# Making the modulation vectors inside the short convolution and the query/key norm

## The diff under test

Phase "mod" is removed. Its twelve tiles are made in two other phases, the first four in "conv" and the other eight in a new phase "qk", which also does the work of "b2_tables", "qk_norm" and "qk_rope". A tile now is the stationary operand, in 4 x 8 blocks of 128x128, and the two silu columns (128x2) are the moving one, so the columns come out of TensorE without a turn: 32 f32 matmuls per tile in place of 8 and 4 small ones. The weight tiles go through a ring of three buffers. The bias and the conditions come in as rows and are turned once. In "conv" the tiles' matmuls are all that TensorE does beyond that turn, and VectorE writes the convolution's result into its place where a transfer did so. In "qk" the 32 blocks of the eight tiles are spread over ten units (a half of 512 tokens of one of five row groups), between each unit's sum matmul and the rotation matmul of the unit before. The logarithm now reads the sums from PSUM on ScalarE, where VectorE first scaled them.

```diff
-def short_conv_phase(nc, name, n_pairs, src, gate_before, gate_after, w, b, left, out):
...
+MOD_STEPS = (4, 8)
+
+
+def modulation_block(nc, acc, w, silu, b):
+
+    for c in range(KD):
+        mm = nc.tensor.matmul(acc, w[:, c, b * P:(b + 1) * P], silu[:, :, c], start=(c == 0), stop=(c == KD - 1))
+    return mm
+
+def conv_modulation_phase(nc, name, ident, u, gate_before, gate_after, taps_w, taps_b, y, c_rows, b_mod, w_mod, silu, bias, cols, n_steps):
+
+
+    w_view = w_mod.rearrange("(c p) n -> p c n", p=P)
+    NB, RING = b_mod.shape[1] // P, 3
...
+        w = [ph.sb(f"w{s}", [P, KD, HALF]) for s in range(RING)]
+        turned = ph.ps("turned", [P, NB + 2 * KD])
+        made = [ph.ps(f"made{n}", [P, 4, 2]) for n in range(n_steps)]
...
+        @block.sync
+        def _(sp):
+            def load_w(n):
+                if n >= RING:
+                    sp.wait_ge(made_ready, n - RING + 1)
+                sp.dma_start(w[n % RING][:, :, :], w_view[:, :, n * HALF:(n + 1) * HALF]).then_inc(w_loaded[n % RING], 16)
+
+            def load_chunk(s):
+                for dst, src in ((z[s][:, 2:], u(s)), (before[s][:, :], gate_before(s)), (after[s][:, :], gate_after(s))):
+                    sp.dma_start(dst, src).then_inc(loaded[s], 16)
+
+            sp.dma_start(vec_rows[0:NB, :], b_mod[0].rearrange("(c p) -> c p", p=P)).then_inc(vec_loaded, 16)
+            for r in range(2):
+                sp.dma_start(vec_rows[NB + r * KD:NB + (r + 1) * KD, :], c_rows[r].rearrange("(c p) -> c p", p=P)).then_inc(vec_loaded, 16)
+            load_w(0)
+            load_chunk(0)
             for i in range(3):
-                sp.dma_start(taps[:, :, i], w[i].rearrange("(c p) -> p c", p=P),
+                sp.dma_start(taps[:, :, i], taps_w[i].rearrange("(c p) -> p c", p=P),
                              allow_slow_non_contiguous=True).then_inc(coef_loaded, 16)
...
+            load_columns(sp, taps_bias[:, :], taps_b, coef_loaded)
+            load_w(1)
+            load_chunk(1)
+            for n in range(2, n_steps):
+                load_w(n)
+
+        @block.tensor
+        def _(pe):
+            pe.wait_ge(vec_loaded, 48)
+            nc.tensor.transpose(turned[:, :], vec_rows[:, :], ident[0:NB + 2 * KD, 0:NB + 2 * KD]).then_inc(vec_turned, 1)
+            pe.wait_ge(silu_ready, 1)
+            for n in range(n_steps):
+                pe.wait_ge(w_loaded[n % RING], 16 * (n // RING + 1))
+                for b in range(4):
+                    mm = modulation_block(nc, made[n][:, b, :], w[n % RING], silu, b)
+                mm.then_inc(made_ready, 1)
+
+        @block.scalar
+        def _(act):
+            act.wait_ge(vec_turned, 1)
+            nc.scalar.activation(sig[:, :], turned[:, NB:], ACT.Sigmoid).then_inc(sig_ready, 1)
 
         @block.vector
         def _(dve):
+            tt, stt = nc.vector.tensor_tensor, nc.vector.scalar_tensor_tensor
...
+            dve.wait_ge(sig_ready, 1)
+            tt(silu[:, :, :].rearrange("p r c -> p (r c)"), sig[:, :], turned[:, NB:], ALU.mult).then_inc(silu_ready, 1)
+            nc.vector.tensor_copy(bias[:, :], turned[:, 0:NB]).then_inc(bias_ready, 1)
+            dve.wait_ge(padded, 2)
+            dve.wait_ge(coef_loaded, 64)
             for s in range(2):
...
+                dve.wait_ge(loaded[s], 48)
+                link(tt(z[s][:, 2:], z[s][:, 2:], before[s][:, :], ALU.mult))
+                link(nc.vector.tensor_scalar(acc[s][:, :], z[s][:, 0:T], taps[:, s, 0:1], taps_bias[:, s:s + 1], ALU.mult, ALU.add))
+                for n in (1, 2):
+                    link(stt(out=acc[s][:, :], in0=z[s][:, n:n + T], scalar=taps[:, s, n:n + 1], in1=acc[s][:, :], op0=ALU.mult, op1=ALU.add))
+                link(tt(y[:, s, :], acc[s][:, :], after[s][:, :], ALU.mult))
+            dve.wait_ge(bias_ready, 1)
+            for n in range(n_steps):
+                dve.wait_ge(made_ready, n + 1)
+                tt(cols[:, 4 * n:4 * n + 4, :], made[n][:, :, :],
+                   bias[:, 4 * n:4 * n + 4].rearrange("p (b o) -> p b o", o=1).to_broadcast([P, 4, 2]), ALU.add).then_inc(cols_ready, 1)
+            dve.wait_ge(cols_ready, n_steps)
+
+def query_key_phase(nc, name, block_ones, rot, src_rows, q_gain, k_gain, cos_d, sin_d, dst_rows, copies, w_mod, silu, bias, cols, first, n_steps):
+
+
+    NQ = len(src_rows)
+    NU, RING = 2 * NQ, 3
+    w_view = w_mod.rearrange("(c p) n -> p c n", p=P)
+    blocks = [(n, b) for n in range(n_steps) for b in range(4)]
+    part = lambda j, k: blocks[len(blocks) * (2 * j + k) // (2 * NU):len(blocks) * (2 * j + k + 1) // (2 * NU)]
+    last_unit = [next(j for j in range(NU) for k in range(2) if (n, 3) in part(j, k)) for n in range(n_steps)]
+    with Phase(nc, name) as ph:
...
+            load_x(0)
+            for g, v in enumerate((q_gain, k_gain)):
+                for b in range(2):
+                    sp.dma_start(gains[64 * b:64 * b + 64, g:g + 1], v.rearrange("(p o) -> p o", o=1)).then_inc(gains_loaded, 16)
+            load_w(0)
+            sp.dma_start(cos[:, :], cos_d).then_inc(tables_loaded, 16)
+            sp.dma_start(sin[:, :], sin_d).then_inc(tables_loaded, 16)
+            for n in range(1, NQ):
+                load_x(n)
+                if n in (1, 3):
+                    load_w(1 + n // 2)
+            for dst, src in copies:
+                sp.dma_start(dst, src).then_inc(copied, 16)
+            for n in range(3, n_steps):
+                load_w(n)
+            for n in range(NQ):
+                sp.wait_ge(out_ready, 2 * n + 2)
+                sp.dma_start(dst_rows[n], out[n][:, :]).then_inc(stored, 16)
+            sp.wait_ge(copied, 16 * len(copies))
+            sp.wait_ge(stored, 16 * NQ)
...
+        @block.tensor
+        def _(pe):
+            def modulation(todo):
+                for n, b in todo:
+                    if b == 0:
+                        pe.wait_ge(w_loaded[n % RING], 16 * (n // RING + 1))
+                        if n >= 2:
+                            pe.wait_ge(cols_ready, n - 1)
+                    mm = modulation_block(nc, made[n % 2][:, b, :], w[n % RING], silu, b)
+                    if b == 3:
+                        mm.then_inc(made_ready, 1)
+
+            def rotate(j):
+                pe.wait_ge(scaled, j + 1)
+                if j >= 2:
+                    pe.wait_ge(sin_ready, j - 1)
+                nc.tensor.matmul(moved[j % 2][:, :], rot[:, :], xn[j % 2][:, :], start=True, stop=True).then_inc(moved_ready, 1)
+
+            for j in range(NU):
+                pe.wait_ge(square_ready, j + 1)
+                if j >= 2:
+                    pe.wait_ge(log_ready, j - 1)
+                nc.tensor.matmul(sums[j % 2][:, :], block_ones[:, :], square[j % 2][:, :], start=True, stop=True).then_inc(sums_ready, 1)
+                modulation(part(j, 0))
+                if j >= 1:
+                    rotate(j - 1)
+                modulation(part(j, 1))
+            rotate(NU - 1)
...
+            def finish(n):
+                dve.wait_ge(made_ready, n + 1)
+                c0 = 4 * (first + n)
+                tt(cols[:, c0:c0 + 4, :], made[n % 2][:, :, :],
+                   bias[:, c0:c0 + 4].rearrange("p (b o) -> p b o", o=1).to_broadcast([P, 4, 2]), ALU.add).then_inc(cols_ready, 1)
...
-def mod_phase(nc, name, ident, c_rows, w_mod, b_mod, cols):
...
-                    for c in range(KD):
-                        mm = nc.tensor.matmul(acc[s][:, :], silu[:, c, :], w_sb[s][:, c, :], start=(c == 0), stop=(c == KD - 1))
-                    mm.then_inc(acc_ready[s], 1)
...
-        at = lambda row0: (lambda c: p[ds(c * P + row0, P), :])
-        short_conv_phase(nc, "conv", 1, at(U1), at(C1), at(B1), A["conv_w"][0], A["conv_b"][0], 2,
-                         lambda c: y[:, ds(c + SB_W // P, 1), :])
+        at = lambda row0: (lambda c: p[row0 + c * P:row0 + (c + 1) * P, :])
+        conv_modulation_phase(nc, "conv", ident, lambda c: at(U1)(c), lambda c: at(C1)(c), lambda c: at(B1)(c), A["conv_w"][0], A["conv_b"][0],
+                              y[:, SB_W // P:SB_W // P + 2, :], [A["c_2"][0], A["c_ctx_2"]], A["b_mod_2"], A["w_mod_2"][0],
+                              M["silu"], M["bias"], M["cols"], MOD_STEPS[0])
...
-    with Phase(nc, "b2") as b2:
-        cols = b2.sb("cols", [P, 6 * KD, 2])
-        mod_phase(nc, "mod", ident, [A["c_2"][0], A["c_ctx_2"]], A["w_mod_2"][0], A["b_mod_2"], cols)
+    with Phase(nc, "b2"):
+        cols = M["cols"]
...
-        with Phase(nc, "b2q") as m:
-            qk, rope_cos, rope_sin = m.sb("qk", [P, 5, T]), m.sb("cos", [P, T]), m.sb("sin", [P, T])
-            load_phase(nc, "b2_tables", [(rope_cos[:, :], A["grid_cos"]), (rope_sin[:, :], A["grid_sin"]),
-                                         (vx[:, 0:T], p[V2:V2 + P, :]), (vx[:, T:T + N_CTX], pc[P:2 * P, :])])
-            norm_phase(nc, "qk_norm", block_ones, qk, qk, [([n], 64) for n in range(5)],
```

(154 more changed lines are left out.)

## The computation

```python
def first_block(...):
    ...
    y_conv = b_c * _causal_depthwise_conv(c_c * u_c, conv_w[l], conv_b[l])
    ...
    x = x + (y * jax.nn.silu(gate)) @ w_out[l]

def qk_heads(u, n_heads, gain, rope):
    b, n, _ = u.shape
    u = rms_norm(u.reshape(b, n, n_heads, HEAD_DIM), gain)
    if rope is not None:
        u = apply_rope(u, rope[0], rope[1])
    return u

def second_block(...):
    sc = jax.nn.silu(c)
    scc = jax.nn.silu(c_ctx)
    ...
        mx = (sc @ w_mod[l] + b_mod[l])[:, None, :]
        mc = scc @ w_mod[l] + b_mod[l]
        sh1, sc1, g1, sh2, sc2, g2 = jnp.split(mx, 6, axis=-1)
        csh1, csc1, cg1, csh2, csc2, cg2 = jnp.split(mc, 6, axis=-1)
        hc = modulate(rms_norm(ctx, norm1_g[l]), csh1, csc1)
        ...
        hx = modulate(rms_norm(x, norm1_g[l]), sh1, sc1)
        yx, _, _ = mixer_sublayer(hx, kc, vc, rope, ...)
        x = x + g1 * yx
        h2 = modulate(rms_norm(x, norm2_g[l]), sh2, sc2)
        x = x + g2 * expert_choice_moe(h2, ...)
```

## The kernel as it stood

| | |
|---|---|
| time, median of 3 runs | 4822.7 us (4816.3 to 4823.88) |
| profiled execution: time, span | 4812.0 us, 4810.1 us |
| mean granted TensorE clock | 0.897 of full speed |
| PE busy | 3956.5 us (82%) |
| weight loads (PEld) busy | 3124.2 us (65%) |
| VectorE busy | 2735.6 us (57%) |
| ScalarE busy | 1976.4 us (41%) |
| DMA | 768.37 MB, mean 160 GB/s |

### Its profile

How to read it: one execution, slowest core, us unless ns; L and a number is a source line. 1 busy time by engine, 2 the same in 40 slices (tenths; PEclk the granted TensorE clock), 3 DMA queues, 4 the chain that set the end, 5 groups by cost and what they waited for, 6 DMA issues and landing times. The chain is left out here.

```text
span 4810.1 us, 51648 instructions
## 1 busy us (share of the span) xinstructions
PE 3956.5 (82%) x18534; PEld 3124.2 (65%) x18534; DVE 2735.6 (57%) x3196; ACT 1976.4 (41%) x2670; POOL 470.4 (10%) x349
## 2 busy tenths in 40 slices
PE   7995756959997797698948999999996997474489
PEld 5884535427885576386746888888885785353477
DVE  4124756132112676675566999999996322445952
ACT  2113543031112465324315777777774112354323
POOL 1000012015000121200000011000100400000010
PEclk8997878979998899799958999999997998787789
DMA  3223122422222201416318999999995222424241
GB/s 94 96 87 89 49 86 60 158 92 79 96 96 80 58 24 37 163 72 206 101 71 341 401 383 380 382 393 381 382 381 187 78 93 95 157 76 120 54 143 67
DMA packets 437325, 768.37 MB, mean 160 GB/s; under 512 B 104895, under 2 KB 260799, under 8 KB 436024
## 3 DMA queue, kind: packets, MB, share of 16 engines
q1 hardware_dynamic: 406760, 686.74, 40.8%
q10 hardware_dynamic: 25808, 62.92, 3.4%
q0 software_dynamic: 4608, 16.78, 1.3%
HBM read 644.85 MB, written 115.87 MB: 158 GB/s over the span
## 5 line engine op out<-in xcount | busy, mean ns | idle before, releaser
L71 PE MATMUL b_in_acc<-b_in_acts_hi,b_in_w_hi 128*128 128x512 f32 (+1 forms) x1456 | 580.4, 399 | 48.4 <-POOL b_in_acts_lo L749 20.6
L72 PE MATMUL b_in_acc<-b_in_acts_lo,b_in_w_hi 128*128 128x512 f32 (+1 forms) x1456 | 573.7, 394 | 0.0
L73 PE MATMUL b_in_acc<-b_in_acts_hi,b_in_w_lo 128*128 128x512 f32 (+1 forms) x1456 | 573.4, 394 | 0.0
L3354 DVE TENSOR_TENSOR experts_w_lo<-top_xT,experts_w_hi 128x2048 fp32r<-128x2048 f32 x192 | 437.4, 2290 | 62.7 <-ACT experts_w_hi L3299 62.7
L66 DVE CAST b_in_w_hi<-b_in_w 128x1024 fp32r<-128x1024 f32 (+1 forms) x91 | 68.0, 750 | 702.0 <-PE b_in_acc L73 702.0
L3354 DVE TENSOR_TENSOR experts_w_lo<-experts_ring,experts_w_hi 128x2048 fp32r<-128x2048 f32 x192 | 435.8, 2288 | 31.8 <-ACT experts_w_hi L3299 29.6
L559 ACT ACTIVATE b_in_out<-b_in_acc 128x512 f32<-128x512 f32 (+1 forms) x182 | 108.9, 599 | 810.8 <-PE b_in_acc L73 808.7
L3299 ACT ACTIVATE experts_w_hi<-top_xT 128x2048 fp32r<-128x2048 f32 x192 | 367.5, 1919 | 126.9 <-PE experts_gate L73 74.8
L3299 ACT ACTIVATE experts_w_hi<-experts_ring 128x2048 fp32r<-128x2048 f32 x192 | 367.7, 1921 | 115.0 <-PE experts_up L73 65.0
L71 PEld LDWEIGHTS b_in_acc<-b_in_acts_hi,b_in_w_hi 128*128 128x128 f32 (+1 forms) x1456 | 275.6, 189 | 129.3 <-POOL b_in_acts_lo L749 34.8
L73 PEld LDWEIGHTS b_in_acc<-b_in_acts_hi,b_in_w_lo 128*128 128x128 f32 (+1 forms) x1456 | 276.6, 190 | 59.1
(11 more groups left out here) (677 smaller groups left out, 8656.4 us busy)
## 6 DMA issues: line engine op xcount, KB each, us to landing
experts_ring<-in_w_gate SPq DMA_DIRECT2D x128, 1024.0 KB, 7.4
top_xT<-in_w_up SPq DMA_DIRECT2D x128, 1024.0 KB, 9.9
experts_ring<-in_w_down SPq DMA_DIRECT2D x64, 1024.0 KB, 9.6
top_xT<-in_w_down SPq DMA_DIRECT2D x64, 1024.0 KB, 9.3
b_in_w<-in_w_in SPq DMA_DIRECT2D x90, 512.0 KB, 3.9
proj<-b_in_out ACTq DMA_DIRECT2D x90, 512.0 KB, 2.7
mod_w<-in_w_mod SPq DMA_DIRECT2D x12, 2048.0 KB
x_spill<-top_xT SPq DMA_DIRECT2D x3, 4096.0 KB, 14.0
```

The costliest lines, as they stand in the source:

```text
L71: nc.tensor.matmul(out, w_hi, x_hi, start=start, stop=False)
L72: nc.tensor.matmul(out, w_hi, x_lo, start=False, stop=False)
L73: return nc.tensor.matmul(out, w_lo, x_hi, start=False, stop=stop)
L3354: nc.vector.tensor_tensor(w_lo[n % HIS][:, :, :], ring[n % RING], w_hi[n % HIS][:, :, :].bitcast(F32), ALU.subtract).then_inc(lo_ready, 1)
```

## On the chip

The kernel now needs 0.57% more time.

The changed kernel takes 4848.74 us (median of 5 runs, 4837.58 to 4850.2) against 4817.95 us before (median of 5 runs, 4813.29 to 4823.88): ratio 1.0057, 95% interval 1.0044 to 1.007, slower. The ratio makes it 27 us; the two medians lie 31 us apart.

What follows compares the result with a forecast made beforehand. TensorE was to become the limit in both host phases, at half clock. Removed phase -107.7, convolution +42, query/key phase +90 summed to about +24 us, so 4846 us, range 4790 to 4862, slower at 0.72.

Steps and rivals of the forecast that it cites:

- The removed phase: Modulation phase, 886.6 to 994.3 us: all of its 107.7 us was to leave the path.
- The convolution: Convolution phase: four tiles at 13.6 us, first about 10 us in, would make it about 66 us, 42 more.
- The query/key phase: Query/key phase: with eight tiles moved in, it would last 157 us instead of 66.4, 90 more.
- The mixed work: Query/key phase, TensorE: 512 small passes, 109 us, and 40 passes of 512 columns, about 36 us.
- the fork: Query/key phase: clock stays at 0.50, total 4846 us, or full clock saves 72 us, total about 4775; partial rise between.
- that branch: Query/key phase at the full clock: half of its TensorE time, 72 us, would go, total about 4775 us.
- The argument for 0.50: Tiles and query/key phase: two stretches of the kernel before, both granted 0.50, were taken to show no clock rise.
- The strong one: Routing's picking, 128x128 weights with four moving columns: 0.213 us a pass at clock 0.50, so 13.6 us a tile.
- The weak one: Query/key norm stretch, long passes 40% busy, stayed at 0.50; here they fill about a quarter, so no rise expected.

## Afterwards

### Why the prediction was right

The main cause, shown: each of the twelve tiles now costs TensorE 64 passes of 0.213 us, 13.6 us, because TensorE ran them at 1.2 GHz, and in both host phases that is the path. With the modulation matmuls cut to one in eight, transfers and waits kept, the kernel fell from 4849 to 4721 us; with 128 moving columns in place of two, the passes, weights, transfers and their order kept and only the filling of the wider operand added, the granted clock rose from 0.50 to 1.00 in the query/key phase and the time fell to 4749 us. With the former orientation, the vectors as weights and the tile moving, put into the same two places, the clock was 0.98 to 1.00 and the time 4758 us. (The kernel before took 4818 us beside the changed kernel and 4815 us beside the others.) The work that took 107.7 us in a phase of its own, at a granted clock of 1.00 from 905 to 995 us, came back as 40.9 us in the convolution and 119 us in the query/key phase. From that comes off what merging the three query/key phases gives by itself: put alone into the kernel before, it shortened them from 66.4 to 42.4 us, 24 less.

- The removed phase was to give 107.7 us, all of it. It did: the stages between the phases kept their lengths to 0.5 us (199.8 after 199.2, 522.2 after 522.4).
- The convolution was to grow by 42 us, with a first tile 10 us in and four of 13.6 us. It grew by 40.9 us: the first pass came at 9.5 us, and the four tiles took from 670.5 us on 54.7 us.
- The query/key phase was to grow by 90 us, to 157. It grew by 95.3, to 161.7. The mixed work was sized at 109 us of small passes and 36 us of passes of 512 columns, 145 us, and took 146 (1458.8 to 1605.0); the difference is the wait for the first tile, 10.9 us and not 8, behind four small loads and the first rows in the queue, and 4.6 us at the end, not 4.
- The clock was the fork: at the full clock half of TensorE's time in the query/key phase, 72 us, would go, and the total would be 4775 us. It stayed at 0.50. The size of that branch was right too: with 128 moving columns and the clock at 1.00 the query/key phase took 94.6 us, 67 less.
- The argument for 0.50 had a strong row and a weak one. The strong one was 27 us of routing with four moving columns, TensorE never idle, granted 0.50; the tiles did as it did, pass for pass. The weak one was a stretch of the query/key norm, TensorE 40% busy with passes of 512 columns, granted 0.50. The next stretch of the same work, which the prediction did not weigh, had been granted 0.74 with TensorE 61% busy (us, busy time of TensorE, its weight loads, VectorE, ScalarE and GpSimd with instructions, granted clock, DMA share, GB/s):

```profile
1545.00:1559.00 14.00, 8.50 (x12) 1.89 (x10) 8.88 (x13) 10.13 (x18) 0.00 (x0) 0.74 0.00 0
```

The merged query/key phase, put into the kernel before without any tile, had a mean granted clock of 0.87. So the long passes by themselves would not have stayed at 0.50, and that a quarter of them among the small ones would not raise the clock was a guess that came true. What holds the clock at 0.50 under a dense stream of such small passes stays open.

- For the most matmul throughput the Trainium skill's page TensorE: Matmul & The Clock Gate, in Why this matters for your kernels, advises to keep TensorE busy continuously. In this case's trace that did not bring the full clock: 54.00 of 54.00 us busy, granted 0.50. The measurement decides.
- The same page, in LDWEIGHTS (loading the stationary operand), has the time of a weight load set by its columns and not by the depth of the contraction; by its formula a load of 128 columns is an estimated 107 ns. This case's passes, each a load of 128 columns and a matmul, come near it at the full clock only: 117 ns with 128 moving columns and 119 ns with one, but 213 ns at the half clock.

### What to carry to other kernels

A matrix times two vectors can keep the vectors or the matrix in the array. The matrix as weights spares the turn of the result, but pays a full weight load for two columns, and here TensorE was granted only half its clock while it did so: 13.6 us a tile where the other orientation, in the same places, took about 8 (7.03 us of passes and 1.05 us of turning) at nearly the full clock. Price such a product by a row of the same kernel with as few moving columns, its granted clock included, and treat work moved under another phase as free only as long as the engine that it lands on has that much slack there. Where a stretch shows TensorE busy throughout at 0.50, try the same passes with a wider moving operand: here that took the kernel from 4849 to 4749 us, and a tile from 13.6 to 7.4 us.

### What the runs showed of the hardware that was not expected

More work took less time: with 128 moving columns in place of 2 (126 of them unused) the same passes went from 0.213 to 0.117 us, and the untouched passes of 512 columns in the same phase from a median of 1.13 to 0.60 us, for 1.35% less than the kernel before. The granted clock of the convolution was 0.50 for 54 us in which TensorE never paused, and 0.92 in the same place, from 671 to 704 us, with the wider operand, although TensorE then paused for transfers (29.65 of 33 us busy). Nor was a narrow pass always slow: in the last phase of the kernel before, eight passes with one moving column took 0.95 us where the granted clock was 1.00, and eight of the same 1.87 us where it was 0.52.
